# A decoder layer on one core: the bias copies and the two gate loads, moved in SyncE's queue

## What was changed

In SyncE's queue the copy of the bias rows to `bias_copies` and the load of gate1 stood behind the load of slot 5, the first value slot. They now stand behind the loads of slots 5 to 8 and the store of gate2's row. The load of gate2, which stood behind the four bias reads, now follows the load of gate1 directly. Both gate loads wait for both gate rows (32) instead of for 16 and 32. The number and size of the transfers stay as they were.

```diff
             def gate_load(i, gate):
 
-                sp.wait_ge(s_row_out, 16 * (i + 1))
+                sp.wait_ge(s_row_out, 32)
                 sp.dma_start(gate[:, :], bass.AP(tensor=gate_rows, offset=i * D, ap=[[0, P], [1, D]])).then_inc(s_gate_in, 16)
...
             for s in range(4):
                 fill(SLOT_T + s, (SLOT_T + s) % 2, wide_rows((VG0, GO0)[s // 2], s % 2))
-                if s == 0:
-                    sp.wait_ge(s_rows_out, 16)
-                    sp.dma_start(bias_copies.ap(), one_row).then_inc(s_bias, 16)
-                    gate_load(0, gate1)
             gate_row_store(1, 5)
+            sp.wait_ge(s_rows_out, 16)
+            sp.dma_start(bias_copies.ap(), one_row).then_inc(s_bias, 16)
+            gate_load(0, gate1)
+            gate_load(1, gate2)
             sp.wait_ge(s_bias, 16)
             sp.wait_ge(s_gate_s, 8)
             sp.wait_ge(s_gate_v, 8)
             for i in range(HEADS // 2):
...
-            gate_load(1, gate2)
             fill(SLOT_O, SLOT_O % 2, out_rows(0, 0))
```

## The computation

```python
ada = cond @ w_ada[l] + b_ada[l]                      # six vectors of 1024
shift1, scale1, gate1, shift2, scale2, gate2 = jnp.split(ada[:, None, :], N_MOD, axis=-1)
h = rms_norm(x) * (1.0 + scale1) + shift1
proj = h @ w_in[l]      # q_a,k_a,v_a | q_g,k_g,v_g | g_out | z_lr
attn = sliding_window_attention(q, k, v, attn_sinks[l], rel_bias)   # scores + T5 bias by distance
...                     # gated linear attention on the other heads -> gla
x = x + gate1 * (concat(attn, gla) @ w_out[l])
h = rms_norm(x) * (1.0 + scale2) + shift2
x = x + gate2 * (square(relu(h @ w_mlp_in[l])) @ w_mlp_out[l])
return rms_norm(x) * final_norm_g
```

## The kernel as it stood

| what | value |
|---|---|
| median of three runs | 1043.59 us (1041.7 to 1044.31) |
| the profiled execution's own time | 1042.2 us |
| its span | 1040.4 us |
| PE busy | 1019.5 us (98%) |
| DVE busy | 697.1 us (67%) |
| granted TensorE clock | 0.998 |
| share of the chain that ended last: PE | 90% |
| share of the chain that ended last: DMA | 4% |

### Its profile

The page is one execution under the profiler, slowest core; times in us unless marked ns, Lnnn a source line. Parts: engine busy times, 40 slices in busy tenths (PEclk is TensorE's granted clock), DMA queues, the critical chain, the costliest instruction groups (busy, mean ns, idle before and its releaser), DMA issues.

```text
span 1040.4 us, 12983 instructions
## 1 busy us (share of the span) xinstructions
PE 1019.5 (98%) x5023; PEld 818.1 (79%) x5023; DVE 697.1 (67%) x926; ACT 473.4 (45%) x786; POOL 93.3 (9%) x123
## 2 busy tenths in 40 slices
PE   5999999999999999999999999999999999999997
PEld 4677777877777888888888888888888888888885
DVE  4566768788885356997554564563659964478886
ACT  7320012377775104865455455456333334345343
POOL 0111210022322000000000000000331000101100
PEclk9999999999999999999999999999999999999999
DMA  9977841300002723137344444238997332555624
GB/s 333 310 219 255 278 155 41 102 1 2 1 1 82 202 81 139 64 110 268 133 161 158 154 161 146 105 122 288 353 379 251 103 101 81 200 184 169 212 104 162
DMA packets 94356, 165.81 MB, mean 159 GB/s; under 512 B 15547, under 2 KB 44636, under 8 KB 94172
## 3 DMA queue, kind: packets, MB, share of 16 engines
q1 hardware_dynamic: 82412, 122.48, 34.8%
q0 software_dynamic: 11888, 42.55, 11.5%
HBM read 127.23 MB, written 39.34 MB: 160 GB/s over the span
## 4 chain that ended last, share of the span: by engine, by line
PE 90%; DMA 4%; DVE 3%; ACT 1%; SPq 1%; issue 1%; DVEq 0%; ACTq 0%
PE bank L1234 28%; PE bank L1184 26%; PE bank L935 15%; PE bank L716 6%; PE bank L1195 3%; PE bank L840 2%; PE bank L966 2%; PE bank L977 1%; PE bank L999 1%; DMA ada_w<-in_w_ada 1%; DMA ada_chunk<-in_w_ada 1%; PE bank L1053 1%; DMA dn_t<-in_w_mlp_out 1%; PE bank L794 1%; PE bank L1064 1%; DMA raw<-in_w_out 1%
## 5 line engine op out<-in xcount | busy, mean ns | idle before, releaser
L1234 PE MATMUL bank<-dn_hi,hid_hi 128*128 128x512 f32 x448 | 174.3, 389 | 0.0
L1234 PE MATMUL bank<-dn_lo,hid_hi 128*128 128x512 f32 x448 | 174.3, 389 | 0.0
L1234 PE MATMUL bank<-dn_hi,hid_lo 128*128 128x512 f32 x448 | 174.3, 389 | 0.0
L2332 ACT ACTIVATE hid_hi<-hid_raw 128x1024 fp32r<-128x1024 f32 x56 | 58.9, 1052 | 153.1 <-PE bank L1234 153.1
L1813 DVE TENSOR_TENSOR hid_lo<-hid_raw,hid_hi 128x1024 fp32r<-128x1024 f32 x56 | 68.4, 1222 | 84.6 <-ACT hid_hi L2332 84.5
L935 PE MATMUL bank<-w_hi,act_hi 128*128 128x512 f32 x252 | 100.6, 399 | 0.4 <-DVE w_lo L1300 0.2
L935 PE MATMUL bank<-w_hi,act_lo 128*128 128x512 f32 x252 | 98.3, 390 | 0.0
L1680 DVE TENSOR_TENSOR up_lo<-up_raw,up_hi 128x1024 fp32r<-128x1024 f32 x48 | 58.7, 1224 | 58.9 <-ACT up_hi L2225 58.9
L935 PE MATMUL bank<-w_lo,act_hi 128*128 128x512 f32 x252 | 98.1, 389 | 0.0
L1234 PEld LDWEIGHTS bank<-dn_hi,hid_lo 128*128 128x128 f32 x448 | 84.1, 188 | 17.6
L1234 PEld LDWEIGHTS bank<-dn_lo,hid_hi 128*128 128x128 f32 x448 | 84.1, 188 | 17.4
(11 more groups left out here) (272 smaller groups left out, 1951.2 us busy)
## 6 DMA issues: line engine op xcount, KB each, us to landing
hidden_forms<-hid SPq DMA_DIRECT2D x56, 512.0 KB, 3.1
hid_raw<-hidden_forms SPq DMA_DIRECT2D x56, 512.0 KB, 4.0
ada_w<-in_w_ada POOLq DMA_DIRECT2D x32, 512.0 KB, 6.9
up_raw<-in_w_mlp_in SPq DMA_DIRECT2D x32, 512.0 KB, 5.4
dn_ring<-in_w_mlp_out POOLq DMA_DIRECT2D x24, 512.0 KB, 5.9
raw<-in_w_in SPq DMA_DIRECT2D x34, 256.0 KB, 4.7
ada_chunk<-in_w_ada SPq DMA_DIRECT2D x16, 512.0 KB, 8.6
dn_t<-in_w_mlp_out POOLq DMA_DIRECT2D x16, 512.0 KB, 8.3
```

What stands on the lines that cost most here:

```text
L1234: mm = pe.matmul(b, (hid_hi, hid_lo)[x][n % 2][:, k, t * P:(t + 1) * P], (dn_hi, dn_lo)[y][n % 2][:, k, :], start=(first and i == 0), stop ...
L2332: a.activation(hid_hi[n % 2][:, ks, :], hid_raw[n % 2][:, ks, :], ACT.Copy).then_inc(s_dhi, 1)
```

## Timing with the edit

Run time stayed within half a per cent, down by 0.2%.

| | before | after |
|---|---|---|
| median of 20 executions each | 1042.47 us | 1040.42 us |
| profiled execution's own time | 1042.2 us | 1039.94 us |
| its span | 1040.4 us | 1038.0 us |
| PE busy | 1019.5 us | 1019.7 us |
| chain that ended last: DMA share | 4% | 1% |

The ratio of after to before is 0.998, with a 95% interval of 0.9973 to 0.9987: a gain of 2.05 us by the medians (1.4 to 2.8 us by the interval). One of the 20 executions before took 2647.18 us and stands apart; without it the median before is 1042.43 us. The change takes one source line away above the engines' code, so L1327 after is L1328 before, L764 is L765, and so on.

The account below looks back on a forecast made before the run. TensorE, busy for 98% of the span, was taken to bound the kernel, so only a piece of its gaps could be won: 1043.6 - 1.5 = 1042.1 us, between 1040.6 and 1043.9.

Parts of the forecast that it names:

- TensorE's wait near 107 us: Between 84 and 115 us TensorE waits 1.5 us for VectorE's sum over the modulation weights; claimed to vanish with the change.
- the shared DMA engines held the weights back: From 84 to 115 us nine weight loads share engines with 2 MB of transfers; without these each should land sooner.
- the copies would fit into the quiet time before the bias reads: Between 166.60 and 195.67 us, 29 us hold the bias copy (11.9 us) and gate loads; nothing added on the path.
- The way to a slower kernel: Transfers from 166.6 us run one after another, 41.1 us; first bias use slips some 7 us: 1049 us; slower, chance 0.05.
- The term "1.5 us": The whole gain claimed: TensorE's 1.5 us wait for VectorE's sum, in the stretch from 84 to 115 us.
- The time started from: The time of the kernel before, 1043.6 us, from which the prediction took off its gain.

## Afterwards

### Why the prediction named the right wait and missed the size

The main cause: in the kernel before, the copy of the bias rows (1,536 KB) and the load of gate1 (512 KB) shared the DMA engines with the modulation weights near 92 to 107 us. VectorE's sum over these weights came late, and TensorE stood still for it for 1.5 to 2.7 us; eight of 29 timed executions also have a lower mean clock, and in one trace the clock is seen to fall behind that gap. With the transfers moved out, the sum ended 6.3 us earlier than in the profile before the change, the wait was gone, and the kernel took 1040.42 us instead of 1042.47.

**That TensorE's wait near 107 us would vanish, and that this is where the gain lies: right.** After the change no wait of TensorE for that sum is left. With the bias copy alone moved the kernel took 1040.22 us, with gate1's load alone moved 1040.48 us, each beside 1042.08 us for the kernel before, and neither has the wait. With gate2's load alone moved it took 1042.24 us, and the wait was 2.3 us.

**That the shared DMA engines held the weights back: right, and it goes about by bytes.** The sum ended at 109.23 us in the mean of the four profiles that had both transfers in the stretch, three of the kernel before and the one with only gate2's load moved (108.79 to 109.69). With 512 KB taken out it ended 1.7 us earlier, with 1,536 KB 5.3 us, with all 2,048 KB 6.7 us; with 1,536 KB added it ended 4.9 us later. That is 3.2 to 3.5 us for each 1,024 KB, from one profile for each amount. Weight loads are issued by GpSimd and the copies by SyncE, so these are different queues. The Trainium skill, page "DMA: Bandwidth & Descriptors", section "Queues, rings and completion order", says that each engine serves the queue rows with work in turn, a packet at a time. By that rule a queue loses turns to any other busy one, and the traces agree: the median landing of a weight load was 11.6 us with 1,536 KB added on SyncE's queue, 6.9 to 9.0 us in three profiles of the kernel before, and 6.7 us with the transfers gone.

**That the copies would fit into the quiet time before the bias reads: right.** They had 28 us (165.4 to 193.5 us); the bias copy landed in 9.7 us and the two gate loads in 6.8 and 8.7. The way to a slower kernel had the transfers going one after another at the crowded stretch's speed. Neither came about: the gate loads were issued 3.5 us behind the copy and ran beside it, and all three took less than the 11.9 and 14.6 us that it reckoned with.

**The term "1.5 us": a step that failed.** The prediction took the wait's length from one profile, and said that "more than 1.5 us can't be had here". The gain was 2.05 us, 0.55 us more than forecast. Two things were left out. First, the length varies: two more profiles of the same kernel show 2.7 and 2.0 us. Second, a gap can cost more than its length: in the profile with 2.7 us the granted clock went from 1.00 to 0.50, which is 1.2 GHz, and the next 48 matmuls took 12.74 instead of 11.10 us, 1.6 us more. The Trainium skill, page "TensorE: Matmul & The Clock Gate", section "Part 1: The HAM clock gate", says that the clock has a half and a full level and that recent activity of the array decides between them. The trace agrees with the two levels, 1.00 and 0.50. It also shows that the fall need not come in the gap itself: here matmuls had run again at full clock for about 1.3 us.

The timed executions weigh the second against the first. Of 29 executions of the kernel before, nine took 1043.97 us in the mean and the other 20 1041.98 us. The nine raise the mean of all by 0.6 us, which is about what the forecast lacked. The 20 lie only 1.3 to 1.6 us above the means of the three kernels without the wait (1040.42 to 1040.64 us), so for them the term of 1.5 us was about right. Eight of the nine have a mean granted clock of 0.996 or 0.997; none of the 44 executions without the wait is below 0.998. That the clock fell at this gap in all nine is inferred from this: it was seen in the trace of one execution only. How the rest divides between longer waits and the clock stays open.

**The time started from: the other step that failed, and the larger error.** The sum began at 1043.6 us, the median of three executions (1041.70, 1043.59 and 1044.31 us), while the wait came from a fourth, which took 1042.2 us. Over 20 executions the median is 1042.47 us, 1.1 us less. By their times two of the three belong with those in which the clock falls, so the start probably held a cost that the sum didn't know of and didn't take off. Both errors point the same way: 1.13 + 0.55 = 1.68 us is what lies between the forecast 1042.1 and the measured 1040.42 us, which is 0.2 us below the forecast's range. The range reached 1.5 us below the forecast, enough for either error alone and not for both. Started from the execution that the wait was read from, the same sum gives 1042.2 - 1.5 = 1040.7 us.

### What to carry to other kernels

A copy that nobody needs for 100 us isn't free if it is issued while another queue feeds the sum that TensorE waits for next: find the quiet stretch by the DMA shares and issue it there. Once the wait is gone more relief buys nothing, so moving either transfer alone gave the full gain. A wait that ends with a landing in a crowded stretch has to be read from several profiles before its length goes into a sum. Compare the granted clocks of the executions too: a gap can cost clock behind it in some of them. And take the starting time from the execution that the waits were read from, or from many: a median of three, here spread over 2.6 us, is no starting point for a range of 3.3 us.

### What the runs showed of the hardware

- TensorE's clock fell behind a gap of 2.7 us, in one execution. Behind waits of 1.5, 2.0 and 2.3 us the granted clock stayed at 1.00; the wait of 2.7 us was followed by about 1.3 us at 1.00, then by 0.50, and by 1.00 again from 115 us on, 5 us behind the wait's end, at a price of 1.6 us. With the bias copy made twice the wait was 6.8 us; the clock fell within it, and the price was 2.2 us. So in these two traces the gap cost more than its own length.
- A DRAM-to-DRAM copy of 1,536 KB that reads one row of 12 KB 128 times landed after 9.3 and 9.7 us in a quiet stretch and 11.8 to 13.8 us in the crowded one. A 512 KB load that reads one row of 4 KB 128 times took 3.6 and 3.7 us in the quiet stretch without the copy, 6.8 and 8.7 us there beside it, 9.4 us in the crowded stretch without the copy, and 14.6 to 15.6 us there behind it. Behind two bias copies it took 21.3 us.
